# A second level of Strassen products in the up projections, two PSUM banks freed, products reordered

## The diff under test

**In pairs p = 1 to 10 of all four stages**, the products P6 and P7 of the two slots are taken together and done by a second level of the same scheme. The left blocks of P6 of both slots (their `s2`) are stacked into one 256 x 512 block, times the 512 x 256 tokens `t2`; the same for P7 (`a21`, and tokens `b12`). These two bigger products are called w = 2 and w = 3 (`INNER`). Each has seven inner products, each of two `pe.matmul` of 128 x 128 weights on 128 tokens, so 28 short `pe.matmul` (56 rows of 128x128) replace 16 long ones (32 rows of 128x256). Pair 0 keeps one level.

**PSUM.** An inner group of seven uses quarters of one bank: w = 2 bank 1, w = 3 bank 2. P4 moves from bank 2 into bank 0, where P1 + P2 stood. Banks 5 and 6 become free and hold `cond_wide`, a copy of the condition row for the slabs (stages 0 and 1), or the convolved value tiles (stages 2 and 3).

**Order.** The order on PE in a pair is P1 of both slots; P1, P6, P7, P5 of w = 2 and of w = 3; P5, P2 of slot 0; P2, P4, P3 of w = 2; P5, P2 of slot 1; P2, P4, P3 of w = 3; then P4 of both slots and P3 of both slots. P4 of a slot now waits until P1 + P2 of that slot has been read (`first_result_read`): for slot 1 in stages 0 and 1 that is DVE's gated product, for the others an operation of ACT.

**DVE.** Ten steps of 128 x 256 per pair become twenty (`pair_step`), fourteen of them on 128 or 384 tokens. The slabs stand behind steps 8, 9, 16 and 17. Eight sums of inner token blocks are formed in pair 0 (`h_inner_dve`).

**POOL and ACT.** POOL forms eight more sums per pair (128 x 256); ACT copies two inner first results.

**Also.** The convolution is done by row tiles, tile 1 of both slots and then tile 0; late constants are loaded at the start of stage 0's down projection instead of in its third pair; the tables of stage 1 use the `cos` and `sin` areas.

```diff
+    order = [(0, "P1"), (1, "P1")] + [(w, name) for w in INNER for name in ("P1", "P6", "P7", "P5")]
+    order += [(0, "P5"), (0, "P2")] + [(2, name) for name in ("P2", "P4", "P3")] + [(1, "P5"), (1, "P2")]
+    order += [(3, name) for name in ("P2", "P4", "P3")]
+    return order + [(0, "P4"), (1, "P4"), (0, "P3"), (1, "P3")]
...
+                for w in INNER if p else ():
+                    pool.wait_ge(tile_done, e0 + EVENTS[k][("up", p - 1, w, "P3") if p > 1 else ("up", 0, 1, "P1")])
+                    pool.wait_ge(combined, combined_up(k, p, 1, 4))
+                    combine(pool, combined_up(k, p, w, 0), inner_left(k, p, w), inner_sums(k, w)[1])
...
+            def inner(p, w, name):
...
+                if name == "P1":
+                    pe.wait_ge(quad, quad_up(k, p - 1, w - 2, "P6") if p > 1 else quad_up(k, 0, 0, "P6" if w == 2 else "P4"))
+                    pe.wait_ge(combined, combined_up(k, p, 1, w))
+                    if p == 1:
+                        pe.wait_ge(in_mixed, 8 * k + 8)
+                if name == "P2":
+                    pe.wait_ge(quad, quad_pair(k, p, 4 if w == 2 else 8))
+                if name in COMBINED_AT:
+                    pe.wait_ge(combined, combined_up(k, p, w, COMBINED_AT[name]))
+                for c in range(2):
+                    mm = pe.matmul(ps[:, inner_bank(w), at:at + P], left[:, c], tokens[:, c],
+                                   start=(name == "P1" and c == 0), stop=(c == 1), skip_group_check=True)
+                mm.then_inc(tile_done, 1)
+
+            def first_result_read(p, w):
+
+                if k >= 2:
+                    pe.wait_ge(last_copied, FC * (k - 2) + 2 * p + w + 1)
+                elif w == 0:
+                    pe.wait_ge(silu_done, FC * k + 2 * p + 1)
+                else:
+                    pe.wait_ge(gated, FC * k + 2 * p + 1)
...
+                        if p > 1:
+                            pe.wait_ge(quad, quad_up(k, p - 1, w, "P4"))
+                        if p == 1:
+                            first_result_read(0, w)
...
+                    if p >= 1 and name == "P4":
+                        first_result_read(p, w)
...
+            if step == 12:
+                done(3, "P3")
+                add(g[0][:, 0:P], u[:, 0:P], inner(3, 0, 1))
+            if step == 13:
+                after(11)
+                add(g[0][:, P:], g[0][:, P:], inner(3, 1, 2))
+            if step == 14:
+                add(g[1][:, 0:P], g[1][:, 0:P], inner(3, 2, 3))
+            if step in (15, 16):
+                w = step - 15
+                done(w, "P5")
+                after(13 if w == 0 else 14)
+                add(quadrants[w][:, 3 * HALF:], g[w], ps[:, 4 * w + 3, 0:HALF])
+            if step in (17, 18):
+                w = step - 17
+                done(w, "P4")
+                add(g[w], g[w], ps[:, 4 * w, 0:HALF])
...
+        SLAB_BEHIND = (8, 9, 16)
...
+                if p == 0:
+                    for w in range(2):
+                        for step in range(1, 6):
+                            first_step(dve, k, w, step)
+                            if step in (3, 5):
+                                ada_slab_dve(dve, k, 2 * w + (step == 5))
+                        h_inner_dve(dve, k, ("t1", "t2", "t4") if w == 0 else ("t3",))
+                    product(p, 0)
+                else:
+                    for step in range(1, 17):
+                        pair_step(dve, k, p, step)
+                        if step in SLAB_BEHIND:
+                            ada_slab_dve(dve, k, 4 * p + SLAB_BEHIND.index(step))
+                    product(p, 0)
+                    pair_step(dve, k, p, 17)
+                    ada_slab_dve(dve, k, 4 * p + 3)
+                    for step in range(18, 21):
+                        pair_step(dve, k, p, step)
+                product(p, 1)
...
+            cond = cond_wide if 4 <= s < 4 * NP else cond_row
...
+            for step in range(1, 6):
+                first_step(dve, k, 1, step)
+            earlier(0, 1)
+            h_inner_dve(dve, k, ("t3",))
+            for p in range(1, NP):
+                earlier(p - 1, 0)
+                product(p - 1, 1)
+                product(p - 1, 0)
+                for step in range(1, 9):
+                    pair_step(dve, k, p, step)
```

379 lines of the change are left out of this document (247 added, 132 removed).

## What the kernel has to compute

```python
D_MODEL = 1024; SEQ = 512; D_FF = 2816

def swiglu(x, w1, w3, w2):
    return (jax.nn.silu(x @ w1) * (x @ w3)) @ w2

def conv_ffn(h, w_up, conv_w, conv_b, w_down):
    up = h @ w_up
    up = lax.conv_general_dilated(
        up, conv_w[:, None, :], window_strides=(1,), padding=[(CONV_W - 1, 0)],
        dimension_numbers=('NWC', 'WIO', 'NWC'), feature_group_count=2 * D_FF) + conv_b
    val, gate = jnp.split(up, 2, axis=-1)
    return (jax.nn.silu(gate) * val) @ w_down

# in the second block, beside the layers:
cond = jax.nn.silu(c)
mod = cond @ ada_w[i] + ada_b[i]
```

## Where the time went without the edit

| what | value |
|---|---|
| median of 3 runs | 2675.46 us (2674.51 to 2677.53) |
| the profiled execution's own time | 2677.81 us |
| span of its trace | 2675.7 us |
| PE busy | 2598.6 us (97% of the span) |
| DVE busy | 1469.6 us (55%) |
| POOL busy | 1002.1 us (37%) |
| ACT busy | 580.7 us (22%) |
| mean granted TensorE clock | 0.983 |

### Its profile

One profiled execution on the slowest core, in us unless ns is written; L12 is line 12 of the kernel. 1 busy time (PEld: TensorE's weight loads), 2 busy tenths in 40 slices (PEclk: granted clock), 3 DMA queues, 4 the chain that ended last, 5 costly groups with the idle time before them and its releaser, 6 DMA issues.

```text
span 2675.7 us, 30783 instructions
## 1 busy us (share of the span) xinstructions
PE 2598.6 (97%) x11982; PEld 2050.4 (77%) x11982; DVE 1469.6 (55%) x2427; ACT 580.7 (22%) x1090; POOL 1002.1 (37%) x808
## 2 busy tenths in 40 slices
PE   8999999999999999999999989999999699999999
PEld 6888889888467888886654568888644568888888
DVE  6554412588656555523498765554552784665521
ACT  2000001422201010002235642222202621222200
POOL 6544432440434454440000253444030884344432
PEclk9999999999999999999999999999999799999999
DMA  6555322211123555321122002222330422222222
GB/s 228 194 178 174 126 87 79 95 64 64 48 79 133 178 167 185 135 88 60 48 63 79 17 32 79 79 95 85 98 95 11 146 92 79 79 80 94 79 89 69
DMA packets 244047, 264.08 MB, mean 99 GB/s; under 512 B 31744, under 2 KB 226112, under 8 KB 243776
## 3 DMA queue, kind: packets, MB, share of 16 engines
q1 hardware_dynamic: 227968, 206.89, 24.5%
q10 hardware_dynamic: 15936, 55.22, 5.7%
HBM read 255.14 MB, written 6.29 MB: 98 GB/s over the span
## 4 chain that ended last, share of the span: by engine, by line
PE 91%; DVE 3%; POOL 2%; ACT 1%; issue 1%; DMA 0%; SPq 0%; DVEq 0%
PE ps L658 39%; PE ps L708 15%; PE ps L1383 6%; PE ps L546 6%; PE ps L1971 5%; PE ps L1202 3%; PE ps L2971 3%; PE ps L2006 2%; PE ps L1356 1%; PE ps L1512 1%; PE ps L1343 1%; POOL phase L3227 1%; PE ps L930 1%; PE ps L2019 1%; DVE hT L1000 1%
## 5 line engine op out<-in xcount | busy, mean ns | idle before, releaser
L658 PE MATMUL ps<-hT,ring 128*128 128x256 f32 x2816 | 655.7, 381 | 3.0 <-DVE hT L1000 1.0
L658 PEld LDWEIGHTS ps<-hT,ring 128*128 128x128 f32 x2816 | 536.8, 191 | 80.1 <-issue 3.5
L658 PE MATMUL ps<-phase,ring 128*128 128x256 f32 x2112 | 499.4, 380 | 2.6 <-DVE act_t L728 2.4
L588 POOL TENSOR_TENSOR ring<-ring 128x512 f32<-128x512 f32 (+1 forms) x124 | 158.4, 1277 | 812.5 <-DMA ring<-in_ffn_w 416.0
L658 PEld LDWEIGHTS ps<-phase,ring 128*128 128x128 f32 x2112 | 402.0, 190 | 58.2 <-DVE act_t L728 2.8
L708 PE MATMUL ps<-phase,ring 128*128 128x256 f32 x1848 | 399.3, 379 | 0.0
L708 PEld LDWEIGHTS ps<-phase,ring 128*128 128x128 f32 x1848 | 351.1, 190 | 47.7
L591 POOL TENSOR_TENSOR ring<-ring 128x512 f32<-128x512 f32 (+1 forms) x124 | 205.6, 1658 | 0.0
L734 DVE TENSOR_TENSOR act_t<-u,ps 128x256 f32<-128x256 f32 x176 | 73.4, 421 | 226.6 <-PE ps L658 226.2
L593 POOL TENSOR_TENSOR ring<-ring 128x512 f32<-128x512 f32 (+1 forms) x124 | 169.7, 1369 | 0.0
L590 POOL TENSOR_TENSOR ring<-ring 128x512 f32<-128x512 f32 (+1 forms) x124 | 157.4, 1270 | 9.7
(11 more groups left out here) (388 smaller groups left out, 3337.9 us busy)
## 6 DMA issues: line engine op xcount, KB each, us to landing
ring<-in_ffn_w SPq DMA_DIRECT2D x60, 1024.0 KB, 5.4
phase<-in_ada_w ACTq DMA_DIRECT2D x96, 512.0 KB, 4.6
ring<-in_ffn_w_up SPq DMA_DIRECT2D x44, 1024.0 KB, 5.1
ring<-in_w_in SPq DMA_DIRECT2D x19, 1024.0 KB, 5.2
ring<-in_attn_w_in SPq DMA_DIRECT2D x14, 1024.0 KB, 5.2
ring<-in_ffn_w_down SPq DMA_DIRECT2D x8, 1408.0 KB, 6.2
ring<-in_ssm_w_glu SPq DMA_DIRECT2D x8, 1024.0 KB, 6.6
ring<-in_ffn_w_down SPq DMA_DIRECT2D x8, 1024.0 KB, 4.9
```

Source lines behind the costliest of these rows:

```text
L588: pool.tensor_tensor(s1, a21, a22, ALU.add).then_inc(combined, 1)
L658: mm = pe.matmul(ps[:, 4 * w + bank_of[name], 0:HALF], left[:, c], right[name](c), start=(opens and c == 0), stop=(c == KC // 2 - 1), skip ...
```

## A guess before measuring

The prediction took PE, busy 97% of the span, as the bound; -25.6 + 29.0 + 8.3 = +11.7 us gave 2689.5 us from the profiled execution, or 2687 us on the median (0.44% slower), range 2666 to 2708.

## On the chip

New time over old: 1.0101, so slower.

The kernel became slower: 2703.03 us median of 4 runs (2699.98 to 2703.93) against 2676.49 us of 4 runs of the kernel before on the same chip, ratio 1.0101, 95% interval 1.0088 to 1.0114. The forecast was 2687 us in a range of 2666 to 2708, slower. The sign is right and the range holds it, but by the two profiled executions the change costs 26.1 us (2703.93 against 2677.81) where the sum said 11.7. Two things are to be explained: the waits that were forecast, and 14 to 15 us that were not.

The account below looks back on a forecast made before the run.

Parts of the forecast that it names:

- The gain, -25.6 us: Pairs 1 to 10, all stages: 56 short rows at 0.112 us replace 32 long at 0.216, 0.64 us per pair.
- The rival of a dearer short matmul: Short matmul costs 0.128 us (2723 us in all) or 0.158 (2790) instead of 0.112; chance 0.06.
- The wait on `gated`, +29.0 us: P4 of slot 1, stages 0 and 1: PE stands about 1.45 us for DVE's gated product in each of 20 pairs.
- The rival of a short wait: P4 of slot 1, stages 0 and 1: stall only 0.25 us if the slab costs nothing, 2663 us, faster; chance 0.20.
- "The cost between pairs 0 and 1", +8.3 us: New work ahead of what PE asks for around the second pair, all four stages: +8.3 us, ends 2 and 16.
- P1 of slot 1 in stages 0 and 1: Between pairs 0 and 1: two token sums ahead of the gated product make PE wait +2.3 us in each stage.
- the middle of pair 0: Stage 0: six token sums (2.1 us) behind a slab delay P4 of slot 1 by +0.5 us.
- Stage 0, forecast +2.8: Boundary of pairs 0 and 1: +2.3 us at P1 of slot 1 and +0.5 in the middle of pair 0.
- Stage 1, forecast -1.0: Boundary: +2.3 us at P1 of slot 1, +0.8 at P2 of w = 2, less today's 2.4 wait and 1.7 clock loss.
- Stages 2 and 3, forecast +3.25 each: Boundary: token sums behind tap operations +1.75 us, then taps, products and steps ahead of PE's next need +1.5; twice, +6.5.
- "If the clock falls in stages 0 and 1": One of the signs that would show the prediction wrong: PE's clock falling in stages 0 and 1.
- "POOL and loads. Cost nothing": GpSimd's slot and inner sums, 15.6 to 17 of 23.5 us a pair, finish with 6 us of cover: no cost.

Follow-up runs that it names:

- e11_inner_twice: e9_all with one of the two matmuls of each inner P7 done twice: median up 19.2 us, steady period 23.97 us instead of 23.52.
- e8_cond_sbuf: Changed kernel with the slabs reading the conditioning row from SBUF in all pairs, as before the change: 2711.5 us.
- e1_product_first: Changed kernel with VectorE's product for P4 of slot 1 ahead of the slab behind step 16, stages 0 and 1: 2679.2 us.
- e9_all: Changed kernel with the gated product behind step 14, GpSimd held at boundaries and last down projection, conv-stage sums t3 earlier and products later: 2656.3 us, ratio 0.9936.
- e4_pair0: Changed kernel with VectorE's pair 0 work reordered in stages 0 and 1: 1.1 us off stage 0, 1.8 off stage 1.
- e10_all_more: e9_all with the first product and pair 0's g sums moved in stages 0 and 1, GpSimd's hold there waiting for sums t3: 2654.7 us.
- e2_p3_between: Changed kernel with P3 of slot 0 placed between the two P4 products on PE, VectorE's order kept: 2692.7 us.

## Afterwards

### Why the prediction was right in sign and short by more than half

**The gain, -25.6 us: right.** 24.17 - 23.52 = 0.65 us per pair, 26 in all, at 0.112 us a row, which e11_inner_twice measured apart. The rival of a dearer short matmul (0.128, or the estimate of 0.158 made with the factor of the Trainium skill, TensorE: Matmul & The Clock Gate, section Back-to-back issue gap) found nothing in either; the rows show 0.112.

**The wait on `gated`, +29.0 us: right.** A standstill of 1.40 us in each of 20 pairs against 1.45 forecast, and 0.11 for the restart, which the sum did not have: 30.2 us. The slab took 1.27 us, without spread. Putting the product ahead of the slab took 24 us of it away, and e8_cond_sbuf, which lengthens the slab, lengthened it. The clock stood at full level there. The rival of a short wait put the standstill at 0.25 us and the time at 2663; the order of e1_product_first gave 0.20, but 2679, because the boundaries cost more than any of the forecasts had.

**"The cost between pairs 0 and 1", +8.3 us, ends 2 and 16: mis-sized.** It measured 19.0, beyond its upper end. The places were right (P1 of slot 1 in stages 0 and 1, both inner waits in stages 2 and 3, the middle of pair 0), the sizes were not:

- Stage 0, forecast +2.8: measured +6.3. The middle of pair 0 was put at 0.5; it was 2.8 us of wait and about 1.7 of low clock. I had costed the six token sums at 2.1 us; beside GpSimd they took 5.2. The wait at P1 of slot 1 was smaller than forecast, 1.3 against 2.3.
- Stage 1, forecast -1.0: measured +0.7, and between -1.7 and +2.4 in the executions that share its code, so the sum here can't be called wrong. Its parts were: the wait at P1 of slot 1 was 4.1 against 2.3, because the slab took 2.17 and each of two token sums 1.48, where I had let GpSimd lengthen one; the clock fell behind it (1.6 us lost), where I had taken its fall off the sum; and the wait at P2 of w = 2 did not come.
- Stages 2 and 3, forecast +3.25 each: measured +5.9 and +6.1. The first wait was right (1.7 and 1.8 against 1.75). The second was 2.1 against 1.5, and I had put no clock behind it: the granted clock of 1702 to 1714 was 0.86, 1.7 us.

Two things are behind these sizes. First, the sum allowed for GpSimd's company only at one token sum of each silu boundary and at the taps of the conv stages, although the change itself gives GpSimd eight more sums a pair (1002.1 us busy before, 1212.1 after). Second, the sum had no fall of the clock behind any new wait, and it fell in all four stages. "If the clock falls in stages 0 and 1" was one of the prediction's own signs of being wrong: it never fell at the `gated` waits of the steady pairs, but once in each stage at the boundary (46.19 and 875.63). Holding GpSimd back at these places returned 11.1 us, falls of the clock included. Of the 7.9 us that were left, the new order in the conv stages of e9_all took 3.3 more. What e9_all has left, 4.7 us, lies mostly in stages 0 (2.9) and 1 (1.3). e4_pair0 and e10_all_more moved work there and only moved the wait, but GpSimd still stretched rows in both, so how much is VectorE's load and how much GpSimd's company is not shown.

**"POOL and loads. Cost nothing": wrong.** I asked only whether PE would wait for GpSimd's sums, and it never did. What I did not ask is on whom they fall when loads land at another time: at the end of stage 3, on the token sums of g. That made 4.2 us in a stage that the sum didn't name (2.6 where the clock stayed up), and one hold took all of it back. Why the first of the two loads lands late there I put down to the slots being freed at the end of a pair; freeing slot 0 by 1.73 us earlier (e2_p3_between) moved the sums by 1.9 us and left the waits, so this is likely and not shown.

The rule behind it stands in the Trainium skill (SBUF — State Buffer, section Who interferes with whom): a VectorE instruction with two SBUF inputs contends with a GpSimd instruction that reads SBUF. The trace agrees: 0.42 us against 1.48 for the same sum. I had cited the other half of it (at most one SBUF input, outside the 2-port modes, no contention), without the exception. It holds for the slab, 1273 ns over 80 of them; a conversion with one SBUF input was stretched all the same (see the last section), and no run shows in which mode it ran. I did not run the first half over all the new instructions, the token sums, every one of which has two.

**The sum.** -26 + 30.2 + 19.0 + 4.2 - 0.9 (the rest of the span) = +26.5, the spans' difference being 26.4. With 19.0 in place of 8.3 for the boundaries and 4.2 in place of nothing for the last down projection the forecast's 11.7 becomes 26.6. These errors point the same way and nothing large cancelled them; the range held the result because it reached 21 us above the forecast.

**What stays open.** How the remaining boundary loss divides between VectorE's load and GpSimd's company; and why the clock fell behind a wait in one execution and not behind the same wait in another. Of the 26 us that the rows give, the up stages of e9_all show 21.3, and the rest went to its boundary waits and the clock behind them.

### What to carry to other kernels

Before an operation is placed ahead of one that the bounding engine waits for, look who reads its result: here one operation without a near reader, 1.27 us long, cost 24 us over 20 pairs, nearly the whole gain of 26, and a move by one place gave it back. When a change adds work on GpSimd, list every VectorE instruction with two SBUF operands that will lie beside it (and see the conversion below), and cost those at the stretched row of the trace (here up to three and a half times), not at their mean. At a boundary where an engine is behind, look at its rows before you reorder: while they were stretched, another order only picked another place for the wait (e4_pair0, e10_all_more); in the conv stages, with GpSimd held back, it took the rest of the loss away (e9_all). A hold of a few us on an engine with slack made no wait on that engine here, but look where its work falls when it is let go: in stage 1 it fell on the next sums that mattered.
